# An eighth half up buffer in the expert ring, with the residual rows kept in memory meanwhile

**Profile.** The page is one execution under the profiler, slowest core; times in us unless marked ns, Lnnn a source line. Parts: engine busy times, 40 slices in busy tenths (PEclk is TensorE's granted clock), DMA queues, the critical chain, the costliest instruction groups (busy, mean ns, idle before and its releaser), DMA issues.

```text
span 681.6 us, 9039 instructions
## 1 busy us (share of the span) xinstructions
PE 619.2 (91%) x3577; PEld 386.3 (57%) x3577; DVE 298.4 (44%) x438; ACT 202.1 (30%) x384; POOL 104.0 (15%) x139
## 2 busy tenths in 40 slices
PE   1789999999999989999999999989999999778894
PEld 0257888876676767676887788634434443223331
DVE  5799879426316576332775926600000000000026
ACT  5378824323334213103001226022212212212212
POOL 6890000002000321001000000211111112110101
PEclk9989999999999999999999999899999999999998
DMA  9952130279755657675163967899999999999972
GB/s 367 424 190 94 48 123 16 112 261 371 272 182 227 239 180 299 249 270 190 56 242 122 416 255 276 348 361 422 413 422 421 419 420 420 418 422 421 380 292 92
DMA packets 30701, 190.03 MB, mean 279 GB/s; under 512 B 5867, under 2 KB 6639, under 8 KB 15556
## 3 DMA queue, kind: packets, MB, share of 16 engines
q1 hardware_dynamic: 21444, 168.55, 62.0%
q0 software_dynamic: 7920, 18.18, 7.4%
q10 hardware_dynamic: 1296, 2.73, 1.0%
HBM read 183.19 MB, written 16.40 MB: 293 GB/s over the span
## 4 chain that ended last, share of the span: by engine, by line
PE 74%; DMA 16%; DVE 4%; SPq 2%; issue 2%; ACT 1%; POOL 0%; DVEq 0%; ACTq 0%; POOLq 0%
PE bank L535 35%; PE bank L901 12%; DMA weights<-in_p_up 10%; PE bank L931 5%; DMA weights<-in_p_ada 4%; PE bank L633 3%; PE bank L513 2%; PE bank L484 2%; DMA working<-in_p_ada 2%; PE bank L544 2%; SPq L1133 1%; PE bank L621 1%; PE bank L874 1%; PE bank L603 1%; PE bank L588 1%
## 5 line engine op out<-in xcount | busy, mean ns | idle before, releaser
L535 PE MATMUL bank<-parts,parts 128*128 128x512 f32 x1080 | 259.1, 398 | 3.7 <-DVE working L1782 2.0
L535 PEld LDWEIGHTS bank<-parts,parts 128*128 128x128 f32 x1080 | 200.3, 188 | 62.4 <-issue 13.5
L1986 DVE TENSOR_TENSOR working<-working,bank 128x256 f32<-128x256 f32 x16 | 6.7, 420 | 190.2 <-ACT working L1447 190.2
L901 PE MATMUL bank<-weights,working 128*64 128x512 f32 x320 | 71.6, 594 | 6.5 <-DMA weights<-in_p_up 6.5
L901 PEld LDWEIGHTS bank<-weights,working 128*64 128x64 f32 x320 | 26.0, 137 | 50.0 <-issue 44.5
L1678 DVE TENSOR_TENSOR parts<-weights,parts 128x4096 fp32r<-128x4096 f32 (+1 forms) x10 | 40.0, 3998 | 31.4 <-ACT parts L1263 31.3
L901 PE MATMUL bank<-working 128*64 128x512 f32 x192 | 43.1, 594 | 5.0 <-DMA working<-in_p_up 5.0
L931 PE MATMUL bank<-weights,working 128*64 128x512 f32 x176 | 40.3, 597 | 6.2 <-issue 4.5
L1466 ACT ACTIVATE working<-bank,working 128x512 f32<-128x512 f32 x32 | 20.4, 685 | 58.3 <-PE bank L931 58.3
L1447 ACT ACTIVATE working<-bank 128x256 f32<-128x256 f32 x16 | 6.2, 384 | 95.9 <-PE bank L901 95.8
L1263 ACT CAST parts<-weights 128x4096 fp32r<-128x4096 f32 x9 | 32.6, 3625 | 5.2 <-DMA weights<-in_p_in 3.6
(11 more groups left out here) (303 smaller groups left out, 718.4 us busy)
## 6 DMA issues: line engine op xcount, KB each, us to landing
weights<-in_p_up SPq DMA_DIRECT2D x18, 2048.0 KB, 24.6
weights<-in_p_in SPq DMA_DIRECT2D x11, 2048.0 KB, 9.4
weights<-in_p_down SPq DMA_DIRECT2D x10, 2048.0 KB, 19.5
working<-in_p_up SPq DMA_DIRECT2D x8, 2048.0 KB, 22.9
working<-in_p_ada SPq DMA_DIRECT2D x12, 1024.0 KB, 6.4
working<-in_p_down SPq DMA_DIRECT2D x10, 1024.0 KB, 22.1
weights<-in_p_ada SPq DMA_DIRECT2D x4, 2048.0 KB, 19.0
working<-in_p_up SPq DMA_DIRECT2D x8, 1024.0 KB, 25.5
```

Source lines behind the costliest of these rows:

```text
L535: ins = mm(o[:, :], x[:, k, 128 * t:128 * t + 128], w[:, k, lo:lo + 512], start=k == 0 and n == 0, stop=k == kt - 1 and n == 2)
L901: ins = mm(ps[2 + u][64 * e:64 * e + 64, :], xgT[:, u, k, 64 * e:64 * e + 64], up_places[place][e][:, o_:o_ + 512], start=k == 0, stop=k = ...
```

**Old kernel.**

- three timed runs: 683.48 us median, 683.46 to 683.93
- span of the profiled execution: 681.6 us
- TensorE matmuls busy: 619.2 us, 91% of the span
- VectorE, ScalarE, GpSimd busy: 298.4, 202.1 and 104.0 us
- bytes moved by DMA: 190.03 MB, 279 GB/s on average
- share of the last chain: TensorE, DMA: 74%, 16%

**Computes.**

```python
x = x + gt1[:, None, :] * (merged @ p['w_out'])          # the residual rows, x2 in the kernel
n2 = modulate(rmsnorm(x, p['norm2']), sh2, sc2)
...
for gi in range(MOE_GROUPS):                              # 4 groups of 8 experts
    h = jax.nn.silu(jnp.einsum('td,edf->tef', t, w1[gi])) * jnp.einsum('td,edf->tef', t, w3[gi])
    out = out + jnp.einsum('tef,efd->td', h * gate[:, gi, :, None].astype(h.dtype), w2[gi])
...
x = x + gt2[:, None, :] * hmoe(n2, ...)
y = rmsnorm(x, final_norm)
```

**Modification.** The ring of up halves has eight places in place of seven. The eighth lies in three pieces on words that the residual rows and the second buffer of rows by channel held. So GpSimd's queue stores the residual rows to `x2_rows` in memory as they are made, the fourth half is loaded when these stores and the transposes of n2 are done, and after the down multiplication of the last but one pair the rows are loaded back to words of the third down buffer. The halves are assigned to places in a new order, so the first pairs' halves stand in other places, and the order of the last weight loads is slightly different: half 30 now comes ahead of the down weights of pair 14.

```diff
-        xgT = at(B0, 2, KD, 128)
+        xgT = at(B0, KD, 128)
...
-        PLACES = 7
+        PLACES = 8
...
+        PIECES = [(0, 0, HALF, at(WORDS - 5 * D, HALF)), (1, 0, HALF // 2, at(WORDS - 3 * D, HALF // 2)),
+                  (1, HALF // 2, HALF, at(B0 + 1024, HALF // 2))]
+        ORDER = (4, 5, 6, 7, 0, 1, 2, 3)
...
+        x2_late = [at(DEAD, D), at(DEAD + D, D), at(B0 + 2048, D)]
...
-                place, of = q % PLACES, A["p_up"][q // 2, :, :, HALF * (q % 2):HALF * (q % 2) + HALF]
+                place, of = ORDER[q % PLACES], A["p_up"][q // 2, :, :, HALF * (q % 2):HALF * (q % 2) + HALF]
                 if place == PLACES - 1:
+                    for e, lo, hi, v in PIECES:
+                        sp.dma_start(v, of[:, e, lo:hi]).then_inc(S[f"up_place{place}"], 16)
...
             sp.dma_start(downs[2][0], A["p_down"][2, :, 0, :]).then_inc(S["down_in2"], 16)
+            sp.wait_ge(S["x2_out"], 32 * T)
+            multiplied(sp, ("n2", 1, 1))
+            up_half(3)
             sp.wait_ge(S["n2_out"], 16 * T)
             sp.wait_ge(S["records_ready"], 1)
...
-                if q % 2 == 1 or q < PLACES + 6:
+                if q % 2 == 0 or q < PLACES + 6:
                     up_load(q)
-                if q % 2 == 0:
+                if q % 2 == 1:
                     down_load((q - PLACES) // 2 + 3)
-                if q % 2 == 0 and q >= PLACES + 6:
+                if q % 2 == 1 and q >= PLACES + 6:
                     up_load(q)
+            down_load(PAIRS - 2)
             THIRD, LATEST = slice(HALF, 3 * HALF // 2), slice(3 * HALF // 2, UP)
-            sp.wait_ge(S["h_half"], PAIRS - 3)
+            sp.wait_ge(S["h_done"], PAIRS - 4)
...
+            sp.wait_ge(S["y_done"], PAIRS - 1)
+            for t in range(T):
+                sp.dma_start(x2_late[t], x2_d[t, :, :]).then_inc(S["x2_back"], 16)
...
-                run(tt(x2[:, t, half], x2[:, t, half], y, ADD), "x3_ready")
+                run(tt(x2_late[t][:, half], x2_late[t][:, half], y, ADD), "x3_ready")
...
+            dve.wait_ge(S["x2_back"], 16 * T)
             dve.wait_ge(S["ys_in0"], 16)
...
+            def kept_rows(t, hf):
+
+                half = slice(512 * hf, 512 * hf + 512)
+                pool.dma_start(x2_d[t, :, half], x2[:, t, half]).then_inc(S["x2_out"], 16)
+
+            for t in range(T):
+                pool.wait_ge(S["x2_ready"], t + 1)
+                kept_rows(t, 0)
             for n, t in enumerate(TILES):
                 pool.wait_ge(S["row_ms"], 1 + n + 1)
                 run(tt(stat[:, 54 + t:55 + t], stat[:, 32 + t:33 + t], half[:, 0:1], ALU.pow), "row_rstd")
+                pool.wait_ge(S["x2_ready"], T + n + 1)
+                kept_rows(t, 1)
```

More of the change, by code:

```diff
@@ L324, in build, with up_words @@
         HALF = UP // 2
-        PLACES = 7
+        PLACES = 8
         up_places = [v[:, :, HALF * h:HALF * h + HALF] for v in (wup[:, 0], wup[:, 1], wup2) for h in range(2)]
         up_places = [[v[:, 0], v[:, 1]] for v in up_places] + [[at(WORDS - 2 * D, HALF), at(B0 + 9600, HALF)]]
+        PIECES = [(0, 0, HALF, at(WORDS - 5 * D, HALF)), (1, 0, HALF // 2, at(WORDS - 3 * D, HALF // 2)),
+                  (1, HALF // 2, HALF, at(B0 + 1024, HALF // 2))]
+        ORDER = (4, 5, 6, 7, 0, 1, 2, 3)
+        def up_words(place, e, lo):
+            if place < PLACES - 1:
+                return up_places[place][e][:, lo:lo + 512]
+            return next(v[:, lo - first:lo - first + 512] for of, first, end, v in PIECES if of == e and first <= lo < end)
         late_rows = [at(WORDS - 5 * D - 2 * UP + u * D, D) for u in range(2)]
@@ L333, in build @@
                  [at(DEAD, DOWN), at(B0 + 2048, DOWN)]]
+        x2_late = [at(DEAD, D), at(DEAD + D, D), at(B0 + 2048, D)]
         def up_arrived(q):
-            return (q // PLACES + 1) * (32 if q % PLACES == PLACES - 1 else 16) + (32 if q % PLACES == 3 else 0)
-        UP_LOADS = 5
-        assert all(len(range(p, 2 * PAIRS, PLACES)) == UP_LOADS for p in range(4))
+            place, loads = ORDER[q % PLACES], q // PLACES + 1
+            return loads * 16 * (3 if place == 7 else 2 if place == 6 else 1) + (32 if place == 3 else 0)
+        UP_LOADS = 4
+        assert UP_LOADS * PLACES == 2 * PAIRS
         def down_loads(n):
@@ L348, in build @@
         n2_d = nc.dram_tensor("n2_rows", (NTOK, D), f32).ap()
+        x2_d = nc.dram_tensor("x2_rows", (T, 128, D), f32).ap()
         y_d = nc.dram_tensor("expert_rows", (2 * NTOK, D), f32).ap()
@@ L362, in build @@
                  "np_found xn2_late bias_ready weights_ready later_work xn2_ready e_in_ready e_out_ready sel_ready records_ready later_records cval_ready cval2_ready "
-                 "np_ready w_split w_high n1_high n1_split ada_in0 ada_in1 glu_in oT_split ogT_split mT_split up_place0 up_place1 up_place2 up_place3 up_place4 up_place5 up_place6 h_half down_in0 down_in1 down_in2 gathered0 gathered1 scattered0 scattered1 rows_out tr_done "
+                 "np_ready w_split w_high n1_high n1_split ada_in0 ada_in1 glu_in oT_split ogT_split mT_split up_place0 up_place1 up_place2 up_place3 up_place4 up_place5 up_place6 up_place7 x2_out x2_back h_half down_in0 down_in1 down_in2 gathered0 gathered1 scattered0 scattered1 rows_out tr_done "
                  "xgT_ready h_done silu_ready hs_ready hTp_done hT_ready y_done y_copied gate_copied idx_copied x3_ready last_up last_down rows_summed y_summed last_half last_by_norm "
@@ L894, in up @@
                             q = 2 * i + k // 4
-                            place = q % PLACES
+                            place = ORDER[q % PLACES]
                             pe.wait_ge(S[f"up_place{place}"], up_arrived(q))
@@ L900, in up @@
                         o_ = 512 * (k % 4)
-                        ins = mm(ps[2 + u][64 * e:64 * e + 64, :], xgT[:, u, k, 64 * e:64 * e + 64],
-                                 up_places[place][e][:, o_:o_ + 512], start=k == 0, stop=k == KD - 1)
+                        ins = mm(ps[2 + u][64 * e:64 * e + 64, :], xgT[:, k, 64 * e:64 * e + 64],
+                                 up_words(place, e, o_), start=k == 0, stop=k == KD - 1)
                 ins.then_inc(S["h_done"], 1)
@@ L1084, in up_half @@
             def up_half(q, e=None):
-                place, of = q % PLACES, A["p_up"][q // 2, :, :, HALF * (q % 2):HALF * (q % 2) + HALF]
+                place, of = ORDER[q % PLACES], A["p_up"][q // 2, :, :, HALF * (q % 2):HALF * (q % 2) + HALF]
                 if place == PLACES - 1:
+                    for e, lo, hi, v in PIECES:
+                        sp.dma_start(v, of[:, e, lo:hi]).then_inc(S[f"up_place{place}"], 16)
+                elif place == PLACES - 2:
                     for e in (range(2) if e is None else (e,)):
@@ L1096, in first_up @@
                 free_place(u * 2 * UP, (u + 1) * 2 * UP)
-                up_half(2 * u)
+                up_half(4 + 2 * u)
                 if u == 0:
-                    up_half(1)
+                    up_half(5)
                 else:
-                    sp.dma_start(wup[:, 1, 0, 2048:3072], A["p_up"][1, :, 0, 2048:3072]).then_inc(S["up_place3"], 16)
-                    sp.dma_start(wup[:, 1, 1, 2048:4096], A["p_up"][1, :, 1, 2048:4096]).then_inc(S["up_place3"], 16)
+                    sp.dma_start(wup[:, 1, 0, 2048:3072], A["p_up"][3, :, 0, 2048:3072]).then_inc(S["up_place3"], 16)
+                    sp.dma_start(wup[:, 1, 1, 2048:4096], A["p_up"][3, :, 1, 2048:4096]).then_inc(S["up_place3"], 16)
             def first_down(u):
@@ L1109, in _ @@
             multiplied(sp, ("yb", 1, T - 1))
-            up_half(4)
-            up_half(5)
-            up_half(6, 1)
+            up_half(0)
+            up_half(1)
+            up_half(2, 1)
             sp.wait_ge(S["s0_out2"], 32)
-            sp.dma_start(wup[:, 1, 0, 3072:4096], A["p_up"][1, :, 0, 3072:4096]).then_inc(S["up_place3"], 16)
+            sp.dma_start(wup[:, 1, 0, 3072:4096], A["p_up"][3, :, 0, 3072:4096]).then_inc(S["up_place3"], 16)
             first_down(0)
@@ L1137, in _ @@
             sp.wait_ge(S["x2_ready"], 2 * T)
-            up_half(6, 0)
+            up_half(2, 0)
             multiplied(sp, ("g1", 1, 1))
@@ L1439, in rows_copy @@
                         act.wait_ge(S["tr_done"], i + 1)
-                    cp(at(B0 + u * 1024 + 512 * c, 512), ps[c][:, :]).then_inc(S["xgT_ready"], 1)
+                    cp(at(B0 + 512 * c, 512), ps[c][:, :]).then_inc(S["xgT_ready"], 1)
             def silu(t, u, first=False):
@@ L1515, in _ @@
                     col = (40, 20)[hf] + t
-                    run(A_(sq3, x2[:, t, 512 * hf:512 * hf + 512], ACT.Square, scale=1.0 / 32.0, accum_out=stat[:, col:col + 1]),
+                    run(A_(sq3, x2_late[t][:, 512 * hf:512 * hf + 512], ACT.Square, scale=1.0 / 32.0, accum_out=stat[:, col:col + 1]),
                         "row_ssq")
@@ L2032, in normed @@
                 dve.wait_ge(S["row_rstd"], 1 + T + t + 1)
```

(5 more changed lines are left out.)

**Effect.** The edit hardly moved the run time (+0.34%).

The changed kernel takes 686.27 us against 683.69 us of the kernel before in the same runs: a ratio of 1.0034 with a 95% interval of 1.0018 to 1.0051. It is slower by 2.6 us, where 3.8 us of gain were forecast. Single executions of one kernel differ by several us (684.20 to 688.40 us for the changed one, and the longest of these is the profiled one), so sizes are taken from medians here, and the traces are read for the mechanism.

A forecast was written before the change was run, and what follows sets the result against it. The prediction took arriving up weights, with DMA engines full at 419 GB/s, to set the end from 561 us on. Sum: 683.5 - 5.0 (extra half loaded early) + 1.2 (rows loaded back) = 679.7 us, range 677.6 to 682.6.

The forecast's parts named there:

- 3.8 us of gain: Whole kernel: forecast to fall from 683.5 to 679.7 us; faster by over 0.2% was given a chance of 0.83.
- the end moves by the bytes that are taken out of the full stretch: Weight stream from 561 us on, DMA engines full at 419 GB/s: loading 2.10 MB before that stretch gains 5.0 us.
- not by any wait in front of a load: End of the weight stream: claimed that waits in front of loads do not move it; no size given.
- the 5.0 forecast: Up weights: one more half, 2.10 MB, loaded before the full stretch, worth 5.0 us at 419 GB/s.
- 1.2 us for loading the residual rows back: Kernel end: 1.57 MB loaded back, 3.8 us of full DMA, sharing engines with a scatter before the expert rows; charged about 1.2 us.
- The extra half fills the hole: From 436 to 448 us the engines move 162, 326 and 199 GB/s, leaving room for 2.3 MB; the half should fit.
- The stores cost little: Residual rows: 1.57 MB of stores, mostly while the engines have holes between 390 and 412 us; no separate charge.
- The single buffer of rows by channel: Claimed to cost nothing, since ScalarE already writes it only after the multiplication before has ended.

**Why the prediction was wrong.**

**The main cause is the order of the weight loads.** The change made the ring of up halves one place deeper, and from half 14 on it also issues each pair's down weights one half later: behind the first half of the next pair, where the kernel before issues them ahead of it. (The swap of half 30 and the down weights of pair 14, the only one that the description of the change names, is the last of a row of such swaps.) TensorE uses the down weights first. With this order alone put into the kernel before, which has seven places and no store or reload, the time rose from 683.57 to 690.03 us. With eight places, and without storing the residual rows and loading them back, the changed order took 685.61 us and the order of use 679.40 us. So the order is worth 6.2 to 6.5 us, more than the place can give.

**Why it cancels the gain.** In the stretch in which the DMA engines are full (418 to 422 GB/s from 480 to 620 us in both kernels), a load arrives when the bytes ahead of it in the queue have been moved. Pair n uses the halves 2n and 2n+1. Ahead of its down weights stand the halves 0 to 2n+1 in the kernel before, of which seven were loaded early: 2n-5 halves in the full stretch. In the changed kernel there are the halves 0 to 2n+2, of which eight were early: 2n-5 again. The up halves come 2.10 MB earlier and are then waited for no more; the down weights come no earlier, and TensorE waits for these. The waits for weights between 560 and 650 us sum to 13.9 us in both kernels, 11.5 us of it at up multiplications before, all of it at down multiplications after. The forecast said that the end moves by the bytes that are taken out of the full stretch, and not by any wait in front of a load. It counted the bytes of the whole stream and not those ahead of the load that is needed next, and it gave the swap of half 30 and the down weights of pair 14 no price. The Trainium skill's page "DMA: Bandwidth & Descriptors" (Queues, rings and completion order) says that on each DMA engine descriptors are taken in ring order; the traces agree: one half put ahead of the last late down weights moved the down multiplication that waited for them from 639.99 to 644.84 us.

The traces also give the two sizes apart. From the start of the second pair's down multiplication to that of the last but one pair's it is 176.3 us in the kernel before and 181.4 us with the late order put into it. With eight places it is 177.5 and 177.6 us in the late order (without and with the storing and loading back of the residual rows), and 172.5 to 172.9 us in the order of use (three kernels). So the late order adds 4.6 to 5.1 us and the place takes away 3.4 to 3.9 us, less than the 5.0 forecast: together 1.2 to 1.3 us longer than before. By the count of halves they would cancel exactly; why the place gives less is not shown.

**Why it is slower and not the same.** The median loss is 2.6 us. The trace of the changed kernel is from an execution of 688.40 us, 2.1 us above its median, so it shows where time goes and not how the 2.6 us divide. In it the last up multiplication ended at 655.88 us in place of 652.02, 3.9 us later, in three parts.

First, 1.45 us at the start of the experts. The first up multiplication began 0.25 us earlier than before, but the first down multiplication took 5.35 us in place of 3.65, with a granted clock of 0.50 from 452 to 454 us. The first two down multiplications, before and then after:

```profile
451.24 3.65 PE L931 MATMUL bank<-weights,working 128*64 128x512 f32 x16 [0.61 <-DVE working L1990]
...
463.69 3.65 PE L931 MATMUL bank<-weights,working 128*64 128x512 f32 x16 [0.56 <-issue]
```

```profile
451.00 5.35 PE L944 MATMUL bank<-weights,working 128*64 128x512 f32 x16 [0.61 <-DVE working L2014]
...
465.14 3.65 PE L944 MATMUL bank<-weights,working 128*64 128x512 f32 x16 [0.56 <-issue]
```

The loads wait for the places that TensorE frees (those of the fourth pair's down weights go out at 456.38 us, as this first down multiplication ends), and the distances above are the same with this delay and without it, so it goes through to the end. Here the forecast's "not by any wait in front of a load" fails a second time. Of the eight profiled executions two have this slow start, that of the changed kernel and that of the changed kernel with the loads in the order of use; how common it is in the others is not shown. Second, 1.26 us by which the way to the last but one pair's down multiplication is longer, as said above. These two make the 2.7 us by which the last late down weights let TensorE go on later, at 642.70 and not at 639.99 us.

Third, 1.2 us because from there to the start of the last up multiplication it took 6.16 us and not 4.94. The waits now come in long pieces. After 4.63, 2.67 and 2.33 us without a matmul the down multiplications of the changed kernel took 5.23, 5.35 and 5.10 us in place of 3.65:

```profile
594.65 5.23 PE L944 MATMUL bank<-working 128*64 128x512 f32 x16 [4.63 <-DMA working<-in_p_down]
...
610.80 5.35 PE L944 MATMUL bank<-weights,working 128*64 128x512 f32 x16 [2.67 <-DMA weights<-in_p_down]
...
627.19 3.65 PE L944 MATMUL bank<-weights,working 128*64 128x512 f32 x16 [2.79 <-DMA weights<-in_p_down]
...
642.70 5.10 PE L944 MATMUL bank<-working 128*64 128x512 f32 x16 [2.33 <-DMA working<-in_p_down]
```

The granted clock around the last one is 0.57 on average (642 to 646 us), part of the time at the lower of its two levels, 1.2 GHz. In the kernel before the pieces were at most 1.8 us and every down multiplication between 560 and 650 us took 3.65 us. The lower clock is seen beyond single executions: the median of the mean granted clock over the span is 0.981 for the changed kernel and 0.990 for the kernel before, and all kernels with the late down weights lie at 0.979 to 0.981.

**The second cost was hidden.** The forecast charged 1.2 us for loading the residual rows back (the reload). In the changed kernel this cost is not seen, because TensorE is late: what comes behind the last up multiplication takes 30.0 us against 29.6. With the loads in the order of use it stands open: 34.5 us, and the whole is 684.92 us, not to be told from before. With the order of use and the reload alone left out, the whole is 680.31 us. So the reload costs 4.6 us by medians where it is not hidden. The reload is then still under way when the expert rows are asked for: these took 8.1 us to land at the least, against 5.7 us before, VectorE's wait for them grew from 4.6 to 8.7 us, and TensorE idled 2.5 us. Part of the 4.6 us is the clock, which fell behind this wait: four matmuls there took 2.73 us in place of 1.72, and with a mean clock of 0.991 this kernel took 681.2 to 683.4 us (four executions), with 0.982 to 0.986 it took 684.9 to 688.1 us (six). The Trainium skill's page "DMA: Bandwidth & Descriptors" (Issuing engines are not separate DMA queues) says that transfers issued by different engines run on the same DMA engines. These runs do not settle it: GpSimd waited 5.9 us for the last scatter beside the reload, 4.5 us without the reload, but 5.5 us without stores and reload. Neither repair alone made the kernel faster, because each of the two costs, order and reload, is as large as the gain, and they cover each other.

**What was right.** The extra half fills the hole: from 436 to 448 us the engines moved 428, 414 and 401 GB/s in place of 162, 326 and 199. With the order of use and without the stores and the reload the gain is 4.2 us, where 5.0 were worked out. The stores cost little: 0.9 us between 679.40 and 680.31, within the spread of the runs. The single buffer of rows by channel shows in no wait of TensorE.

**What to carry to other kernels.**

When DMA is full, count for each load the bytes ahead of it in the queue: a deeper ring of one operand brought nothing here, since it came with another operand, needed sooner, put behind the extra loads. Issue in the order of use, even where a later place comes free first. And bytes that are moved to the end of a kernel are to be priced against what is loaded there on the path, with the main stretch as short as it is hoped to become, since a late main stretch hides them.

**What the runs showed of the hardware that was not expected.**

After single waits of 2.33, 2.67, 2.69 and 2.77 us the next 16 matmuls took 5.10 to 5.35 us in place of 3.65, while after waits of 2.79 us (in the changed kernel) and 2.88 us (in the kernel before with late down weights) they took 3.65. Shorter waits mostly left the clock up, but not always: a wait of 1.93 us (eight places, loads in the order of use, residual rows stored but not loaded back) and one of 0.61 us (the first down multiplication of the changed kernel, shortly after a wait of 1.28 us) also stood before 5.35 us. So the length of the wait alone does not tell in these runs whether the clock falls. The Trainium skill's page "TensorE: Matmul & The Clock Gate" (HAM oscillation) describes matmul groups that start at the lower clock after waits for DMA; the rows after the long waits agree, and in the changed kernel the last of them cost 1.2 us on the path beside the wait itself.
